# Moving the convolution's diagonals from GpSimd to VectorE, half of its evictions from ScalarE to VectorE, and two norm outputs from ScalarE to GpSimd

### Which function is being tuned?

```python
def conv_pool_mixer(x, w_in, conv_w, conv_b, norm_g, norm_b, pool_w, pool_scale, w_out):
    proj = x @ w_in
    u, gate, hp = proj[..., :D_CONV], proj[..., D_CONV:2 * D_CONV], proj[..., 2 * D_CONV:]
    a = conv_module(u, gate, conv_w, conv_b, norm_g, norm_b)   # u*sigmoid(gate), depthwise conv, LN, silu
    b = pool_module(hp, pool_w, pool_scale)
    return jnp.concatenate([a, b], -1) @ w_out
# every part: x <- LayerNorm(ALPHA * x + w * gate * f(modulate(x, shift, scale)))
xp = layer_norm(ALPHA * xp + mp[5] * yp, ln_g[i, 1], ln_b[i, 1])
hp = modulate(xp, mp[6], mp[7])                                # input of the next part
```

### What was edited?

There are three parts. VectorE makes the diagonals in 16 pieces of 1024 columns instead of GpSimd's 4 of 4096: eight pieces ahead of the last four gating products, and two after each of these. For `tb` 1 and 2, VectorE evicts the second convolution bank, and ScalarE only the first; the order of VectorE's own work in these stretches is interleaved accordingly. For two norms, the mixer's at `tb` 0 and the third SwiGLU's at `tb` 2, GpSimd writes `H` and ScalarE only `X`.

```diff
+POOL_INPUT = ((1, 0), (3, 2))
 def act_ln_stat(self, e, sub, tb, c):
+        if sub == 'conv' and tb:
+            e.wait_ge(*self.conv_out_v.at((c, tb, 1)))
 def act_ln_out(self, e, sub, tb, c):
-        e.activation(out=self.H[:, c, sl], in_=t, func=AF.Identity, ...)
+        if (sub, tb) not in POOL_INPUT:
+            e.activation(out=self.H[:, c, sl], in_=t, func=AF.Identity, ...)
         e.activation(out=self.X[:, c, sl], in_=t, func=AF.Identity, ...)
+    def pool_ln_input(self, e, sub, tb, c):
+        r = 1 if tb < 2 else 0
+        e.wait_ge(*self.ln_norm.at((sub, tb, c)))
+        e.tensor_scalar(out=self.H[:, c, tokens(sub, tb)], in0=self.ln_tile(sub, tb, c), scalar1=self.FV[:, 2 * sub + 2, r, c:c + 1],
+                        scalar2=self.FV[:, 2 * sub + 3, r, c:c + 1], op0=ALU.mult, op1=ALU.add).then_inc(...)
 def pool_mixer(self, e):
-        e.wait_ge(*self.ln_out.at((0, 1, 7)))
-        for i in range(4):
-            taps = self.VEC[:, CO_CW + 64 * i:CO_CW + 64 * (i + 1)]
-            e.tensor_tensor(out=self.DG[:, i, :]..., in0=self.IDB.unsqueeze(1).to_broadcast([128, 64, 64]),
-                            in1=taps.unsqueeze(2).to_broadcast([128, 64, 64]), op=ALU.mult)
+        for c in range(KC):
+            self.pool_ln_input(e, 1, 0, c)
+    def dve_conv(self, e, i, tb):
+        e.wait_ge(*self.filled.at(('cv', i, tb)))
+        out, src, bias = self.conv_views(i, tb, 1)
+        for r in range(2):
+            rows = slice(64 * r, 64 * r + 64)
+            e.tensor_scalar(out=out[:, :, :, r], in0=src[rows], scalar1=bias[rows], scalar2=None, op0=ALU.add).then_inc(...)
 def act_conv(self, e, i, tb):
-        for half in range(2):
+        for half in range(1 if tb else 2):
+    def dve_taps(self, e, i, part):
+        taps = self.VEC[:, CO_CW + 64 * i + 16 * part:CO_CW + 64 * i + 16 * part + 16]
+        o = e.tensor_tensor(out=self.DG[:, i, 1024 * part:1024 * part + 1024]..., in0=self.IDB.unsqueeze(1).to_broadcast([128, 16, 64]),
+                            in1=taps.unsqueeze(2).to_broadcast([128, 16, 64]), op=ALU.mult)
 def dve_mixer(self, e):
         self.dve_ln_part(e, 0, 2, 8, self.GATED)
+        for i in range(2):
+            for part in range(4):
+                self.dve_taps(e, i, part)
         for i, tb in self.UG_LAST:
             self.dve_cglu(e, i, tb)
+            for part in range(2):
+                self.dve_taps(e, 2 + i // 2, i % 2 * 2 + part)
 ...
-        self.dve_ln_var(e, 'conv', 0)
-        for c in range(4):
-            self.dve_ln_norm(e, 'conv', 0, c)
+        e.wait_ge(*self.dt_done.at(3))
+        for i, tb in self.CV[1]:
+            self.dve_conv(e, i, tb)
+            if i == 0:
+                self.dve_ln_var(e, 'conv', 0)
+            else:
+                self.dve_ln_norm(e, 'conv', 0, i - 1)
+        self.dve_ln_norm(e, 'conv', 0, 3)
 ...
-        for n in range(5):
-            self.dve_ln_part(e, 1, 0, n, self.FIVE)
+        for i, tb in self.CV[2]:
+            self.dve_conv(e, i, tb)
+            self.dve_ln_part(e, 1, 0, i, self.FIVE)
+        self.dve_ln_part(e, 1, 0, 4, self.FIVE)
 def pool_mla(self, e):
+        for c in range(KC):
+            self.pool_ln_input(e, 3, 2, c)
```

More of the change, by code:

```diff
@@ L276, in signals @@
         self.ln_cast, self.ln_sq, self.ln_std, self.ln_out = s('ln_cast'), s('ln_sq'), s('ln_std'), s('ln_out')
+        self.ln_input = s('ln_input')
+        self.conv_out_v = s('conv_out_v')
         self.mod_a, self.sigm, self.pa_done, self.pw_scaled = s('mod_a'), s('sigm'), s('pa_done'), s('pw_scaled')
@@ L438, in h_ready @@
             return (self.mod_d if c % 2 else self.mod_a).at((c, tb))
+        if (sub - 1, tb) in POOL_INPUT:
+            return self.ln_input.at((sub - 1, tb, c))
         return self.ln_out.at((sub - 1, tb, c))
@@ L448, in act_ln_stat @@
             e.wait_ge(*was)
-        e.wait_ge(*(self.conv_out.at((c, tb, 1, 1)) if sub == 'conv' else self.resid.at((sub, c, tb))))
+        if sub == 'conv' and tb:
+            e.wait_ge(*self.conv_out_v.at((c, tb, 1)))
+        e.wait_ge(*(self.conv_out.at((c, tb, 0 if tb else 1, 1)) if sub == 'conv' else self.resid.at((sub, c, tb))))
         e.activation(out=self.XB[2 * i][:, 0:w], in_=src, func=AF.Copy).then_inc(*self.ln_cast.up((sub, tb, c)))
@@ L538, in dve_ln_norm @@
             e.wait_ge(*self.ln_out.at((sub, tb, c - 3)))
+            if (sub, tb) in POOL_INPUT:
+                e.wait_ge(*self.ln_input.at((sub, tb, c - 3)))
         elif self.ln_before:
             e.wait_ge(*self.ln_out.at(self.ln_before))
+            if self.ln_before[:2] in POOL_INPUT:
+                e.wait_ge(*self.ln_input.at(self.ln_before))
         e.tensor_tensor(out=t, in0=src, in1=self.MEAN[:, 0:w], op=ALU.subtract).then_inc(*self.ln_cent.up((sub, tb, c)))
@@ L558, in act_ln_out @@
         r = 1 if tb < 2 else 0
-        e.activation(out=self.H[:, c, sl], in_=t, func=AF.Identity, scale=self.FV[:, 2 * sub + 2, r, c:c + 1],
-                     bias=self.FV[:, 2 * sub + 3, r, c:c + 1])
+        if (sub, tb) not in POOL_INPUT:
+            e.activation(out=self.H[:, c, sl], in_=t, func=AF.Identity, scale=self.FV[:, 2 * sub + 2, r, c:c + 1],
+                         bias=self.FV[:, 2 * sub + 3, r, c:c + 1])
         e.activation(out=self.X[:, c, sl], in_=t, func=AF.Identity, scale=self.VAX[:, 0, sub * 8 + c:sub * 8 + c + 1],
                      bias=self.VAX[:, 1, sub * 8 + c:sub * 8 + c + 1]).then_inc(*self.ln_out.up((sub, tb, c)))
+    def pool_ln_input(self, e, sub, tb, c):
+        r = 1 if tb < 2 else 0
+        e.wait_ge(*self.ln_norm.at((sub, tb, c)))
+        e.tensor_scalar(out=self.H[:, c, tokens(sub, tb)], in0=self.ln_tile(sub, tb, c), scalar1=self.FV[:, 2 * sub + 2, r, c:c + 1],
+                        scalar2=self.FV[:, 2 * sub + 3, r, c:c + 1], op0=ALU.mult, op1=ALU.add).then_inc(*self.ln_input.up((sub, tb, c)))
     EIGHT = [(), (0, 1), (2,), (3,), (4,), (5,), (6,), (7,)]
@@ L773, in pool_mixer @@
     def pool_mixer(self, e):
-        e.wait_ge(*self.idb_in.at(0))
-        e.wait_ge(*self.vec_in.at(0))
-        e.wait_ge(*self.ln_out.at((0, 1, 7)))
-        for i in range(4):
-            taps = self.VEC[:, CO_CW + 64 * i:CO_CW + 64 * (i + 1)]
-            e.tensor_tensor(out=self.DG[:, i, :].rearrange("p (k c) -> p k c", c=64), in0=self.IDB.unsqueeze(1).to_broadcast([128, 64, 64]),
-                            in1=taps.unsqueeze(2).to_broadcast([128, 64, 64]), op=ALU.mult).then_inc(*self.dg_done.up(i))
         e.wait_ge(*self.filled.at(('pw', 3, 2)))
@@ L823, in pe_conv @@
         for half in range(2):
-            b[half], was = self.banks.take(('cv', i, tb, half), self.conv_out, (i, tb, half, 1))
+            if half and tb:
+                b[half], was = self.banks.take(('cv', i, tb, half), self.conv_out_v, (i, tb, 1))
+            else:
+                b[half], was = self.banks.take(('cv', i, tb, half), self.conv_out, (i, tb, half, 1))
             e.wait_ge(*was)
@@ L899, in act_conv_norm, with conv_views @@
                      bias=self.vcol(CO_CNB + c)).then_inc(*self.ln_out.up(('conv', tb, c)))
+    def conv_views(self, i, tb, half):
+        return (self.CO[tb % 2][64 * half:64 * half + 64, i, :].rearrange("p (s m r) -> p s m r", s=2, r=2),
+                self.ps[self.bank[('cv', i, tb, half)]][:, 0:256].rearrange("p (s m) -> p s m", s=2), self.vcol(CO_CB + 2 * i + half))
+    def dve_conv(self, e, i, tb):
[3 more added lines that the diff above has]
+            rows = slice(64 * r, 64 * r + 64)
+            e.tensor_scalar(out=out[:, :, :, r], in0=src[rows], scalar1=bias[rows], scalar2=None, op0=ALU.add).then_inc(*self.conv_out_v.up((i, tb, r)))
     def act_conv(self, e, i, tb):
         e.wait_ge(*self.filled.at(('cv', i, tb)))
-        for half in range(2):
-            out = self.CO[tb % 2][64 * half:64 * half + 64, i, :].rearrange("p (s m r) -> p s m r", s=2, r=2)
-            src = self.ps[self.bank[('cv', i, tb, half)]][:, 0:256].rearrange("p (s m) -> p s m", s=2)
-            bias = self.vcol(CO_CB + 2 * i + half)
+        for half in range(1 if tb else 2):
+            out, src, bias = self.conv_views(i, tb, half)
             for r in range(2):
@@ L1002, in dve_cglu @@
                         in1=self.TA[self.ta[('g', i, tb)]].rearrange("p (s m q) -> p s q m", s=2, q=2), op=ALU.mult).then_inc(*self.cglu.up((i, tb)))
+    def dve_taps(self, e, i, part):
+        if i == 0 and part == 0:
+            e.wait_ge(*self.idb_in.at(0))
+            e.wait_ge(*self.ln_out.at((0, 1, 7)))
+        taps = self.VEC[:, CO_CW + 64 * i + 16 * part:CO_CW + 64 * i + 16 * part + 16]
+        o = e.tensor_tensor(out=self.DG[:, i, 1024 * part:1024 * part + 1024].rearrange("p (k c) -> p k c", c=64),
+                            in0=self.IDB.unsqueeze(1).to_broadcast([128, 16, 64]), in1=taps.unsqueeze(2).to_broadcast([128, 16, 64]), op=ALU.mult)
+        if part == 3:
+            o.then_inc(*self.dg_done.up(i))
     def dve_mixer(self, e):
@@ L1039, in dve_mixer @@
```

(8 more changed lines are left out.)

### What does the profiler show before the change?

The page is one execution under the profiler, slowest core; times in us unless marked ns, Lnnn a source line. Parts: engine busy times, 40 slices in busy tenths (PEclk is TensorE's granted clock), DMA queues, the critical chain, the costliest instruction groups (busy, mean ns, idle before and its releaser), DMA issues.

```text
span 2058.6 us, 31356 instructions; the slowest of 8 cores (2038.4 to 2058.6 us)
## 1 busy us (share of the span) xinstructions
PE 1915.0 (93%) x11195; PEld 933.6 (45%) x11195; DVE 875.5 (43%) x1325; ACT 805.5 (39%) x1221; POOL 358.2 (17%) x386
## 2 busy tenths in 40 slices
PE   2999999969889999999999999978999789999997
PEld 1444444425444444444444444434555434444446
DVE  1222225676356222246522214655776574222157
ACT  1222113434887111125511113566777485111135
POOL 1111025650000100136100014500000000000244
PEclk9999999989989999999999999999999999999999
DMA  9966653830213655433342320417768741422202
GB/s 181 202 117 111 108 96 62 135 56 2 52 28 56 113 103 98 91 69 57 57 82 45 57 43 1 81 34 132 139 128 137 128 90 22 82 49 43 43 37 88
DMA packets 162549, 167.52 MB, mean 81 GB/s; under 512 B 126360, under 2 KB 128860, under 8 KB 162144
## 3 DMA queue, kind: packets, MB, share of 16 engines
q0 software_dynamic: 31280, 119.22, 33.5%
q1 hardware_dynamic: 131120, 46.30, 10.9%
HBM read 245.83 MB, written 8.26 MB: 123 GB/s over the span
## 4 chain that ended last, share of the span: by engine, by line
PE 81%; ACT 7%; DMA 4%; DVE 4%; issue 3%; SPq 0%; POOL 0%; DVEq 0%; ACTq 0%; POOLq 0%
PE ps L676 44%; PE ps L690 21%; ACT big L1435 2%; PE ps L805 2%; DMA big<-w 2%; DMA big<-w_ada 1%; PE ps L847 1%; PE ps L1410 1%; DVE big L518 1%; PE ps L369 1%; PE ps L833 1%; PE ps L816 1%; PE ps L508 1%; PE ps L1123 1%; DMA big<-big 1%
## 5 line engine op out<-in xcount | busy, mean ns | idle before, releaser
L676 PE MATMUL ps<-big 128*128 128x512 bf16 x4224 | 920.3, 380 | 2.7 <-DMA big<-w 2.5
L676 PEld LDWEIGHTS ps<-big 128*128 128x128 bf16 x4224 | 412.6, 98 | 498.9 <-issue 8.9
L735 DVE TENSOR_TENSOR big<-ps,big 128x512 bf16<-128x512 f32 x264 | 182.6, 692 | 691.9 <-PE ps L676 666.8
L690 PE MATMUL ps<-big 128*128 128x512 bf16 (+1 forms) x2288 | 459.7, 363 | 0.0
L716 ACT ACTIVATE big<-ps 128x512 f32<-128x512 f32 x264 | 157.2, 597 | 681.6 <-PE ps L676 681.5
L690 PEld LDWEIGHTS ps<-big 128*128 128x128 bf16 x2288 | 222.9, 98 | 230.6
L605 DVE SCALAR_TENSOR_TENSOR big<-ps,big 128x512 f32<-128x512 f32 (+1 forms) x152 | 109.5, 722 | 255.9 <-PE ps L690 210.5
L660 POOL DMA_DIRECT2D big<-w x88 | 47.3, 544 | 874.8 <-PE ps L676 304.8
L544 DVE TENSOR_TENSOR big<-big 128x512 f32<-128x512 f32 (+1 forms) x164 | 150.2, 916 | 30.1 <-ACT big L528 14.1
L482 POOL TENSOR_TENSOR big<-big 128x512 f32<-128x512 f32 (+1 forms) x78 | 103.0, 1321 | 179.6 <-DVE big L605 179.2
L1484 DVE TENSOR_REDUCE big<-ps 128x1 f32<-128x1536 f32 x64 | 112.4, 1757 | 50.6 <-PE ps L1335 50.4
(11 more groups left out here) (136 smaller groups left out, 1407.7 us busy)
## 6 DMA issues: line engine op xcount, KB each, us to landing
big<-w POOLq DMA_DIRECT2D x88, 512.0 KB, 6.8
big<-w_ada POOLq DMA_DIRECT2D x72, 512.0 KB, 8.1
big<-w POOLq DMA_DIRECT2D x32, 704.0 KB, 6.9
big<-xT SPq DMA_DIRECT2D x6, 1024.0 KB, 15.3
yT<-big SPq DMA_DIRECT2D x16, 256.0 KB, 2.0
big<-cp_w_in POOLq DMA_DIRECT2D x6, 512.0 KB, 13.4
big<-cp_w_out POOLq DMA_DIRECT2D x4, 512.0 KB, 17.0
big<-w_o POOLq DMA_DIRECT2D x4, 512.0 KB, 8.9
```

Source lines behind the costliest of these rows:

```text
L676: o = e.matmul(self.ps[b[m]], lhsT=self.WJ[j % NSLOT][:, m, k, :], rhs=self.H[:, k, sl], start=k == 0, stop=k == KC - 1)
L690: o = e.matmul(self.ps[b][:, 0:w], lhsT=self.WC[c][:, j, :], rhs=self.G[:, min(tb, 2), j, t0:t0 + w], start=j == 0, stop=j == NJ - 1)
L735: e.tensor_tensor(out=self.G[:, tb, j, :], in0=self.ps[self.bank[('up', f, j, tb, 1)]], in1=self.TA[self.ta[('up', f, j, tb)]], op=ALU.mul ...
```

### How fast was the old version?

| | us |
|---|---|
| median of 3 runs | 2058.94 |
| all runs | 2055.45, 2058.94, 2128.27 |
| the profiled execution's own time | 2060.52 |
| its span (slowest of 8 cores: 2038.4 to 2058.6) | 2058.6 |
| TensorE busy | 1915.0 (93%) |
| VectorE, ScalarE, GpSimd busy | 875.5, 805.5, 358.2 |

### Did it help?

Run time went down by 1.2%.

The changed kernel is faster: the ratio of its time to the time before is 0.9877 (95% interval 0.9864 to 0.9891), that is 25 us of 2059 us. Its runs took 2031.94, 2036.28 and 2036.69 us; executions of any kernel that were slowed by a lower clock on the cores of a die are left out, here and in every comparison.

A forecast was written before the change was run, and what follows sets the result against it. TensorE (93% busy) was taken to bound the kernel, so only closing its gaps in the mixer pays: 18 + 3 - 2 + 7 + 3 + 2 + 1 = 32 us, hence 2027 us, range 2011 to 2045.

The forecast's parts named there:

- main term: Gated projections in the mixer: with the diagonals off GpSimd, nearly all of TensorE's 19.28 us gap returns, about 18 us.
- the third convolution block: Third convolution block: ScalarE sheds about 10 us of work, returning some 7 us of TensorE waits and 3 us of slow clock.
- slow clock behind it: Stretch after the mixer's largest gap, at granted clock 0.83: a warm clock should return about 3 us more.
- one core for all: Mixer: TensorE's 19.28 us gap, read from one timeline, was taken for the kernel, with about 18 us expected back.
- The price on VectorE: Mixer: diagonal pieces of about 1.15 us, 18 us in all, start pooling 2 to 3 us later; one or two reach the end.
- the second bank on VectorE: Second convolution block: half of each eviction leaves ScalarE, for a gain of 2 us.
- The latents: At the latents, behind the mixer: a gain of 1 us.
- The forecast way to a slower kernel: Mixer: GpSimd's outputs and VectorE's broadcast pieces hold VectorE up, both norms stretch, about 2105 us; chance of slower 0.02.

### Why was the prediction right in its main term and 7 us too large in sum?

The time was forecast at 2027 us, 32 us less than 2059 (1.6%, where the prediction says just under 2%); the ratio of 0.9877 is worth 25 us. The time lies within the forecast range and on the forecast side. What failed is one term, the third convolution block: 10 us were forecast there and 3.4 us came. Two smaller misses nearly cancel: the projections gained 23.3 us where 21 were forecast, and the mixer's later start and what lies behind it lost 2.0 us (1.1 + 0.9) where 1 us was to be gained.

**The main cause: GpSimd's run of diagonals held up VectorE's products of two SBUF tiles.** The prediction read it from a VectorE product of 128x512 that took 21.97 us instead of 0.69 us and ended with GpSimd's 28.09 us run, and from the gap of 19.28 us on TensorE behind it. Moving the diagonals to VectorE and nothing else gave a ratio of 0.9891, 22 of the 25 us; putting them back alone in the changed kernel gave back a hold of 23.66 us and a gap of 20.97 us. Forecast were 18 us of gap and 3 us of slow clock behind it; on the slowest core the projections became 23.3 us shorter (86.89 to 63.64 us).

That VectorE waits for GpSimd and not for its data is shown by its neighbours. Products and copies with an operand in PSUM kept 0.68 to 0.69 us throughout GpSimd's run, and only those with both inputs in SBUF were held, as on core 0 before the change, where GpSimd's run lasts from 406.72 to 436.17 us:

```profile
421.89 7.36 DVE L544 TENSOR_TENSOR big<-big 128x512 f32<-128x512 f32 x1
429.17 0.68 DVE L1001 TENSOR_TENSOR big<-ps,big 128x512 bf16<-128x512 f32 x1
429.77 6.94 DVE L541 TENSOR_TENSOR big<-big 128x512 f32<-128x512 f32 x1
```

The Trainium skill, SBUF — State Buffer, section "Who interferes with whom", says that a VectorE instruction with two SBUF inputs contends with a GpSimd instruction that reads SBUF. The Trainium skill, SBUF — State Buffer, section "SBUF: two separate sides", says that the one that starts first has the shared ports for the whole instruction and the other blocks. The traces agree on who contends. They differ on how long: with the run cut into 16 instructions of 1.9 us, three cores still showed one hold of 25.3 to 25.4 us across all of them, and the kernel took 2058.9 us, as before.

**The step that was right by luck: one core for all.** The forecast took the slowest core's trace for the kernel. Only three of eight cores had the long hold; on the other five the projections took 75.5 to 78.1 us and the move gained 12 to 14 us there. The metric is the slowest core, and three cores had the long hold in the profile of the kernel before, as in that of the kernel with GpSimd's diagonals cut into 16 pieces, so the reading carried.

**The price on VectorE: right.** A piece was put at 1.15 us and took 1.14 us (9.16 us for eight). The forecast was 2 to 3 us later pooling: its first step started 9.71 us ahead of the first convolution matmul before (484.75 to 494.46) and 7.46 us after (464.89 to 472.35), 2.25 us later. With the diagonals alone moved, the first two convolution blocks took 70.6 us against 67.8 us. In the full change they are back at 67.9 us, because the second bank on VectorE gives 2.7 us back; with the diagonals back on GpSimd and the bank on VectorE they took 65.3 us. The forecast put that at 2 us. The two cancel, as forecast.

**The term that failed: the third block, 10 us forecast (7 us of waits and 3 us of slow clock), 3.4 us measured.** The forecast counted that ScalarE loses 10 us of work there and took TensorE's waits on it, 1.58, 3.46 and 2.16 us, as gone. It didn't add up what VectorE would then have to do. VectorE got four evictions of 1.0 us in the same stretch as the products of the norm, which it made there before too. The windows view gives a stretch's length, then busy us and count of TensorE, its weight loads, VectorE, ScalarE and GpSimd, then TensorE's granted clock. The stretch of TensorE's long waits, from 10.9 us after the block's first matmul, on the slowest core after the change (core 0) and then before it (core 7):

```profile
551.00:570.00 19.00, 12.04 (x113) 6.64 (x110) 17.38 (x25) 14.61 (x25) 7.62 (x8) 0.93 0.00 0
```

```profile
572.40:593.30 20.90, 12.67 (x109) 6.40 (x105) 12.38 (x19) 20.37 (x35) 0.00 (x0) 0.81 0.00 0
```

Before, ScalarE was busy 20.37 of 20.9 us and VectorE 12.38. After, VectorE is busy 17.38 of 19 us and ScalarE 14.61. TensorE's waits there were 0.73, 1.58, 3.46 and 2.16 us, together 7.9; they are now 1.09 us on ScalarE and 5.70 us on VectorE, together 6.8. So the waits shrank by 1.1 us. The other 2.2 us of the 3.4 are slow clock that went away: over the block the same matmuls kept TensorE busy 58.62 us at a granted clock of 0.90 before and 56.40 us at 0.95 after. One long wait remains, and the slow clock behind it: from 568.8 to 572.7 us, after the 5.70 us of waiting, the granted clock is 0.50, the lower of its two levels (1.2 GHz), and eight matmuls take 3.62 us. Before the change they took it twice, behind the waits of 3.46 and 2.16 us:

```profile
587.42 3.62 PE L847 MATMUL ps<-big 128*128 128x512 bf16 x8
...
594.10 3.62 PE L847 MATMUL ps<-big 128*128 128x512 bf16 x8
```

Load isn't all. TensorE's long wait ends with VectorE's variance of the third convolution norm (L526 to L530). The sums for it were complete at 560.77 us, but VectorE came to it only at 565.67 us, behind the norm products in its queue. No run tests another order. The slowest core after:

```profile
560.39 0.38 PE L518 MATMUL ps<-big 128*128 128x512 bf16 x1
...
565.67 0.68 DVE L526 TENSOR_SCALAR big<-ps 128x512 f32<-128x512 f32 x1
...
567.25 0.69 DVE L530 SCALAR_TENSOR_TENSOR big<-ps,big 128x512 f32<-128x512 f32 x1
```

A part of VectorE's load is the old effect in small. The timeline of the changed kernel, slowest core:

```profile
554.60 0.69 DVE L558 TENSOR_TENSOR big<-big 128x512 f32<-128x512 f32 x1
555.21 0.68 DVE L555 TENSOR_TENSOR big<-big 128x512 f32<-128x512 f32 x1
555.47 1.07 POOL L583 TENSOR_SCALAR big<-big 128x512 bf16<-128x512 f32 x1 [1.79 <-DVE big L558]
556.00 1.07 DVE L558 TENSOR_TENSOR big<-big 128x512 f32<-128x512 f32 x1
557.10 1.01 DVE L930 TENSOR_SCALAR big<-ps,big 64x256 f32<-64x256 f32 x2
```

Where one of GpSimd's outputs runs, VectorE's product takes 1.07 us instead of 0.69; five such cost 1.9 us (5 x 0.38) in this block.

Neither engine alone was the limit any more. As changed, the third block took 66.9 us in the mean of the cores and TensorE's long wait there was on VectorE. With this block's evictions back on ScalarE it took 66.3 us, with long waits on both engines; with the norm outputs back on ScalarE 67.7 us, with the long waits on ScalarE alone. These are single traces, and two traces of the same block differ by 0.5 us (66.9 and 66.5), so that what each engine is worth there is hardly resolved. But 4 us moved off VectorE won no more than 0.6 us: ScalarE's work had shrunk and VectorE's had grown to nearly the whole stretch, and a term for that stretch had to be bounded by the second-longest engine.

**The latents: forecast 1 us, nothing seen.** What lies behind the mixer took 1426.9 us after and 1426.0 us before on the slowest cores.

**The forecast way to a slower kernel** was that GpSimd's outputs and VectorE's pieces would hold VectorE up again. The pieces held nothing up, and of the eight outputs in the mixer five held a product up, by 0.38 us each.

### What carries over to other kernels?

A VectorE instruction that takes many times its usual time, with both inputs in SBUF, beside a GpSimd instruction that reads SBUF, can be held by it, as here; look there before blaming its data, and look at all cores, since only some may show the worst form. Move GpSimd's work off the stretch where VectorE's products are needed at once; cutting it into shorter instructions helped five cores of eight here and the slowest not at all. When work is moved off the engine that is last in a stretch, add it to the new engine's own work in that stretch first: the gain ends where the second-longest engine begins.

### What did the runs show of the hardware that was not expected?

A run of GpSimd instructions can hold VectorE to its end: over 4 instructions of 7.05 us (hold 21.97 us) or over 16 of about 1.9 us (25.3 us), on 10 of 24 cores in three traces (the kernel before, the changed kernel with the diagonals back on GpSimd, and the kernel before with GpSimd's diagonals in 16 pieces). On the other 14, VectorE was let in between two GpSimd instructions, after at most 7.4 us and 2.4 us; there it cost GpSimd something too, 7.50 us instead of 7.05 for an instruction before which VectorE was let in. In those 24 cores the long form went with GpSimd's run starting after VectorE's last small memset had begun; the kernel before with one more memset on VectorE, which reverses that order, showed no long hold in its profile, but no better time (ratio 1.0006), so the cause is not known.

VectorE made the same 1024 columns of diagonals in 1.14 us (9.16 us for eight) that GpSimd made in about 1.9 us (29.77 us for 16).
